# Where the low parts of two activations and the weight buffers begin in SBUF

## The diff under test

UL no longer follows UH directly: a gap puts it at (448 + 128) mod 512 = 64. HL begins 32 words (128 bytes) later in the region, so it too begins at 64 modulo 512. The base weight buffers begin at 256 modulo 512 in place of 0. The overlays, and all other split activations, stay where they were modulo 512. No instruction is added, removed or put in another order.

```diff
-ROUND, MOVING, STILL = 512, 448, 0
+ROUND, MOVING, STILL = 512, 448, 256
...
         gap("GAP_U", MOVING)
-        UH, UL = sb("UH", [P, DK, T], FR), sb("UL", [P, DK, T], FR)
+        UH = sb("UH", [P, DK, T], FR)
+        gap("GAP_L", (MOVING + 128) % ROUND)
+        UL = sb("UL", [P, DK, T], FR)
         gap("GAP_W", STILL)
...
-        HH, HL = overlay("HH", [P, FK, T], 0), overlay("HL", [P, FK, T], FK * T)
+        HH, HL = overlay("HH", [P, FK, T], 0), overlay("HL", [P, FK, T], FK * T + 32)
```

## What the kernel has to compute

```python
def swiglu(x, w_in, w_out):              # w_in 1024 x 5632, w_out 2816 x 1024
    a, b = jnp.split(x @ w_in, 2, axis=-1)
    return (jax.nn.silu(a) * b) @ w_out

for l in range(DEPTH):
    x = x + 0.5 * swiglu(rmsnorm(x, ffn1_norm[l]), w_ffn1_in[l], w_ffn1_out[l])
    u = rmsnorm(x, mix_norm[l])
    ...
    x = x + merged @ w_out[l]
    x = x + 0.5 * swiglu(rmsnorm(x, ffn2_norm[l]), w_ffn2_in[l], w_ffn2_out[l])
```

## The kernel as it stood

| | |
|---|---|
| time, median of 3 runs | 2807.2 us (2802.94 to 2809.39) |
| the profiled execution | 2810.7 us, span 2808.8 us |
| TensorE matmul busy | 2748.0 us, 98% of the span, 21,992 matmul records |
| TensorE weight load busy | 2609.6 us, 93% |
| VectorE / ScalarE / GpSimd busy | 1840.6 / 1299.5 / 70.8 us |
| DMA | mean 169 GB/s, 474.50 MB |
| chain that ended last, by engine | TensorE 89%, VectorE 7%, ScalarE 3%, DMA 1% |
| the chain's costliest lines | L1059 33%, L960 32%, L1080 16% |

### Profiler output for the unedited kernel

One profiled execution on the slowest core, in us unless ns is written; L12 is line 12 of the kernel. 1 busy time (PEld: TensorE's weight loads), 2 busy tenths in 40 slices (PEclk: granted clock), 3 DMA queues, 4 the chain that ended last, 5 costly groups with the idle time before them and its releaser, 6 DMA issues.

```text
span 2808.8 us, 51128 instructions
## 1 busy us (share of the span) xinstructions
PE 2748.0 (98%) x21992; PEld 2609.6 (93%) x21992; DVE 1840.6 (66%) x3008; ACT 1299.5 (46%) x1860; POOL 70.8 (3%) x66
## 2 busy tenths in 40 slices
PE   8999999999999999999999999999999999999998
PEld 8999799999999879999999887899999998878997
DVE  6678576665666766767666557666666654666675
ACT  5445444444444545444544334444464433444443
POOL 0000100000000010000000001100000000110000
PEclk9999999999999999999999999999999999999999
DMA  7554456555555355555565643355556565434553
GB/s 262 188 166 131 126 171 199 180 186 190 195 170 181 106 161 174 176 196 185 195 200 169 193 137 118 94 184 181 180 180 196 171 204 140 135 91 155 195 194 107
DMA packets 481280, 474.50 MB, mean 169 GB/s; under 512 B 47104, under 2 KB 464416, under 8 KB 480928
## 3 DMA queue, kind: packets, MB, share of 16 engines
q1 hardware_dynamic: 477472, 460.75, 51.4%
q0 software_dynamic: 3584, 10.49, 1.4%
HBM read 464.91 MB, written 6.29 MB: 168 GB/s over the span
## 4 chain that ended last, share of the span: by engine, by line
PE 89%; DVE 7%; ACT 3%; DMA 1%; issue 1%; SPq 0%; DVEq 0%; ACTq 0%
PE ps L1059 33%; PE ps L960 32%; PE ps L1080 16%; PE ps L1197 2%; PE ps L1121 2%; DVE WL L1890 2%; PE ps L1166 1%; ACT WH L1511 1%; PE ps L1007 1%; PE ps L1011 1%; PE ps L1003 1%; DMA RAW<-in_w_in 0%; PE ps L991 0%; DMA RAW<-in_w_branch 0%; DVE X L1880 0%
## 5 line engine op out<-in xcount | busy, mean ns | idle before, releaser
L1890 DVE TENSOR_TENSOR WL<-RAW,WH 128x2048 fp32r<-128x2048 f32 (+2 forms) x390 | 871.5, 2241 | 444.2 <-ACT WH L1511 442.2
L1511 ACT ACTIVATE WH<-RAW 128x2048 fp32r<-128x2048 f32 (+2 forms) x398 | 737.0, 1866 | 147.5 <-DMA RAW<-in_w_in 79.3
L1080 PE MATMUL ps<-HH,WH 128*128 128x256 f32 x1408 | 391.2, 278 | 0.0
L1080 PE MATMUL ps<-HH,WL 128*128 128x256 f32 x1408 | 391.2, 278 | 0.0
L1080 PE MATMUL ps<-HL,WH 128*128 128x256 f32 x1408 | 391.2, 278 | 0.0
L960 PE MATMUL ps<-UH,WH 128*128 128x256 f32 x1328 | 377.3, 284 | 5.2 <-DVE WL L1890 5.2
L960 PE MATMUL ps<-UL,WH 128*128 128x256 f32 x1328 | 369.1, 278 | 0.0
L960 PE MATMUL ps<-UH,WL 128*128 128x256 f32 x1328 | 369.0, 278 | 0.0
L1059 PE MATMUL ps<-UH,WH 128*128 128x256 f32 x2688 | 366.3, 279 | 0.8 <-DVE WL L1890 0.7
L1059 PE MATMUL ps<-UL,WH 128*128 128x256 f32 x2688 | 363.4, 278 | 0.0
L1059 PE MATMUL ps<-UH,WL 128*128 128x256 f32 x2688 | 363.3, 278 | 0.0
(11 more groups left out here) (326 smaller groups left out, 3708.6 us busy)
## 6 DMA issues: line engine op xcount, KB each, us to landing
RAW<-in_w_ffn_in SPq DMA_DIRECT2D x88, 1024.0 KB, 5.0
RAW<-in_ffn_wi SPq DMA_DIRECT2D x88, 1024.0 KB, 4.9
RAW<-in_w_in SPq DMA_DIRECT2D x86, 1024.0 KB, 5.2
RAW<-in_w_ffn_out SPq DMA_DIRECT2D x32, 1024.0 KB, 4.7
RAW<-in_ffn_wo SPq DMA_DIRECT2D x32, 1024.0 KB, 4.8
RAW<-in_w_out SPq DMA_DIRECT2D x16, 1024.0 KB, 4.8
RAW<-in_w_ffn_out SPq DMA_DIRECT2D x16, 768.0 KB, 4.2
RAW<-in_ffn_wo SPq DMA_DIRECT2D x16, 768.0 KB, 4.1
```

Of the source, the lines that this page charges most:

```text
L1080: last = nc.tensor.matmul(bank(n + side, 0, T), a[:, k, side * P:(side + 1) * P], b[:, k0 + k, :], start=k0 + k == 0 and a is wh and b is ...
L1511: nc.scalar.activation(split_ap(s, part_high(s)), raw_ap(s), ACT.Copy).then_inc(weights_high, 1)
L1890: v_.tensor_tensor(split_ap(s, part_low(s)), raw_ap(s), split_ap(s, part_high(s)).bitcast(FP), ALU.subtract)\
```

## Measured

The kernel now needs 1.5% more time.

The changed kernel takes 2849.6 us (median of 4 runs, 2847.9 to 2851.1) against 2807.1 us for the kernel before (4 runs, one more than in its table): a ratio of 1.0154, 95% interval 1.0131 to 1.0176. It is slower by 42 us. The profiled execution took 2851.1 us, its span 2849.3 us against 2808.8 us before.

What follows compares the result with a forecast made beforehand. The prediction took TensorE to bound the feed-forward stages, with matmul distance alone able to move. Three slow parts turning fast save 3 x 6.8 = 20 us: 2807 - 20 = 2787 us, 8 times in 10 between 2740 and 2838.

Steps and rivals of the forecast that it cites:

- TensorE as the bound, and the distance between matmuls as the one thing that can move: Feed-forward stages: TensorE's records cover the whole stretch at full granted clock, so only the distance between matmuls can change the time.
- Two rhythms, with 6.8 us between them per feed-forward part: Feed-forward parts: identical matmuls run at 117.8 or 113.4 ns; the slower costs 6.8 us a part, in three of eight.
- Moving the weight buffers by 256 bytes does nothing in itself: First block: slabs already alternate between 0 and 256 modulo 512 without a pace change, so moving base buffers should do nothing.
- High and low parts in different halves of 256 bytes break up the slower rhythm: Likeliest case, feed-forward parts: three slow parts become fast, saving 3 x 6.8 = 20 us; faster by over 0.2% given 0.45.
- The way to the slower side: Low part's roughly 5,700 matmuls go at 118.7 instead of 113.4 ns, at most 30 us, ending at 2837 us; slower 0.29.
- The 118.7 ns of the memory projection: Memory projection: streamed operands at 128 modulo 512 go at 118.7 ns, slower than either rhythm, taken to show addresses matter.
- The rhythm may hang on timing alone: Third case, feed-forward parts: rhythm switches between parts with equal addresses, so no change; within 0.2% given 0.26.

## Looking back

### Why the prediction was wrong

The main cause of the measured 42 us: the low part begins 128 bytes away from the high part modulo 256, and a stream that alternates between the two does not hold the faster of TensorE's two rhythms. All eight feed-forward parts run at 117.8 ns a matmul (118.72 us per 1008), where five ran at 113.4 ns (114.26 us) before. In the one part whose first matrix is broken up by waits for weights, the changed kernel starts anew nine times at 113.4 ns and falls to 117.8 ns nine times, at the first matmuls on the low part. With the low parts moved alone the kernel took 2851.3 us, all of the loss; with the weight buffers moved alone it took 2811.3 us, a ratio of 1.0011 with an interval across 1. Why 128 bytes matter inside the chip is not shown.

- TensorE as the bound, and the distance between matmuls as the one thing that can move: right. At a granted clock of 1.00 its records cover the feed-forward windows before and after.
- Two rhythms, with 6.8 us between them per feed-forward part: right, and it is the unit of the result. Five parts times 6.8 us are 34 us of the 40.5 us by which the spans differ; the other 6.5 us lie in the stretches between and were not followed further.
- Moving the weight buffers by 256 bytes does nothing in itself: right (1.0011).
- "High and low parts in different halves of 256 bytes break up the slower rhythm", which was to make the three slow parts fast and save 20 us: this is the step that failed, and it failed in its sign. The places differ and the rhythm is broken up, but it is the fast one. In the changed kernel 16 matmuls on the high part took 1.82 us and the next 16, on the low part, 1.88 us; after a restart eight on the high part took 0.91 us, and the same kind 0.94 us once the low part had been through. The profile before had no row in which high and low part lay at different places modulo 256, so the sign was a guess.
- The way to the slower side (the low part's own place slows its matmuls), 2837 us at most: right in direction, wrong in the mechanism and so mis-sized, because the slowdown was put on the low part's own matmuls, a third of them, at 118.7 ns. In fact all three kinds go at 117.8 ns. With high and low part both at 64 modulo 512 the kernel took 2826.8 us, a ratio of 1.0089, and had two feed-forward parts at 114.24 us: the place of the low part alone does not exclude the fast rhythm, though it seems to make it rarer. The 118.7 ns of the memory projection, whose parts lie at the same place, was no model for it. It was read from rows in which the memory is the held operand and the weights are streamed. Earlier in the same projection, where the memory is streamed, two rows 42 matmuls apart give (421.94 - 416.96) / 42 = 118.6 ns, so the pace there does not show that a streamed operand's place matters:

```profile
416.96 0.28 PE L960 MATMUL ps<-MEML,WH 128*128 128x256 f32 x1
...
421.94 0.28 PE L960 MATMUL ps<-MEML,WH 128*128 128x256 f32 x1
```

- "The rhythm may hang on timing alone": in part. With equal places it does switch from part to part, and with the weight buffers moved it fell differently on the parts at an unchanged time. But with places 128 bytes apart none of the parts was fast. With the low parts alone moved, by 256 bytes, the kernel took 2807.2 us against 2811.9 us for the kernel before beside it, a ratio of 0.9977.

### What to carry to other kernels

Where a TensorE stream alternates between two streamed operands, such as the high and the low part of a split float32, let them begin at the same place modulo 256 bytes, as both distances without a loss here do (0 and 256); 128 bytes of padding between them cost 1.5% here without changing an instruction. When an engine is busy all the time at full clock, divide a piece of its chain by its count: two paces for identical work are visible there, and not in the busy share, which was 98% before and after (weight load 93%). When reading a slower stream, look at what the pace does after the suspect operand has gone by, since the harm can stay in the stream and be far larger than the suspect's own share.

### What the runs showed of the hardware

TensorE ran identical pairs of weight load and matmul (128x128 held, 256 columns streamed) in two steady rhythms, 113.4 and 117.8 ns from start to start, at the same granted clock of 1.00, for a hundred microseconds on end. It changes between them at restarts, as at 1416 us in the kernel before, from 0.94 to 0.90 us for eight matmuls. In the four traced kernels whose high and low parts agree modulo 256, no unbroken stretch of the feed-forward parts changed its rhythm on the way. With operands 128 bytes apart it changes also when the stream goes over to the other operand: nine times out of nine restarts in the changed kernel, and, with only the hidden layer's low part moved, in all five feed-forward parts whose whole first matrix was fast (113.4 ns a matmul, then 117.8 ns in the second). It came back from the slow one while the stream ran on once in the changed kernel's feed-forward parts, for 16 matmuls on the high part. The Trainium skill, "TensorE: Matmul & The Clock Gate", section "Back-to-back issue gap", gives 262 cycles for an isolated matmul of 256 columns at 2.4 GHz, 109.2 ns as an estimate worked out from it. Both rhythms measured here, of pairs of weight load and matmul, are longer, and for these pairs the measurement decides.

The rhythms may also account for much of the spread of the kernel before. In 23 executions it took from 2796.1 to 2820.6 us, as much as 3.6 feed-forward parts that change their rhythm; the kernel with only the low parts moved, in whose trace no part is fast, stayed within 2847.6 and 2852.8 us, though in four executions only. That the spread comes from the rhythm is argued from this and from the profiles in which other parts were fast; not every execution was traced. What picks the rhythm at a start, and why a common place of 64 seems to give the slow one more often than 448 (six of eight parts in one trace against three), stays open.
